# The depthwise convolution of a two-layer trunk in 32x32 instead of 64x64 tiles of TensorE

## The edit

The table `VT` is itself the weights. Each 32x32 matrix is loaded into one of the 16 tiles of the array, and consecutive matmuls go to another group of rows. A pair of quarters is 128 matmuls instead of 64, each of 32 rows, 32 weight columns and 128 moving columns. They write four banks, and the pair signals once at its end. `CW`, its 64 builds on VectorE, and the constants for them are gone; `VT` moves into the memory that `CW` had, so that its loads of blocks 0 and up are issued at other points, and the region where `WZ` 8 to 11 land is no longer shared with `VT`: their load waits for no build. The order of the evacuated channels, of the stores and of the biases follows.

```diff
-BUILD_AT = {5: 0, 6: 1, 7: 2, 8: 3}
...
-        CW = [at(f"CW{i}", [GP, ND, 64], BF16, 66048 + 16384 * i) for i in range(2)]
-        VT = [at(f"VT{i}", [GP * ND * PH], BF16, 111104 + 4096 * i) for i in range(2)]
+        VT = [at(f"VT{i}", [GP * ND * PH], BF16, 82432 + 4096 * i) for i in range(2)]
...
                 if k == 0:
                     e.wait_ge(s_ur, NTN * (j + 1))
+                    e.wait_ge(d_v[j % 2], 16 * (j // 2 + 1))
                 if qd == 0:
                     e.wait_ge(s_hn2, NBLK)
-                e.wait_ge(s_cw, qd + 1)
+                if k % 2 == 1:
+                    return
                 if qd >= 2:
-                    e.wait_ge(s_cva, GU * (qd - 1))
-                    e.wait_ge(s_cvd, qd - 1)
-                pt = Dp[CPAIR[qd % 2]]
+                    e.wait_ge(s_cva, GU * qd)
+                    e.wait_ge(s_cvd, qd)
                 for m in range(GU):
                     for d in range(ND):
-                        for h, c in ((0, 0), (1, 1), (0, 1), (1, 0)):
-                            g = 2 * GU * k + 2 * m + c
-                            ins = e.matmul(pt[64 * c:64 * c + 64, 512 * h + QV * m:512 * h + QV * (m + 1)],
-                                           lhsT=CW[j % 2][64 * h:64 * h + 64, g, d, :], rhs=UR[j % 2][64 * h:64 * h + 64, g, HQ - d:HQ - d + QV],
-                                           start=(d == 0), stop=(d == ND - 1), tile_position=(64 * h, 64 * c))
-                ins.then_inc(s_cv, 1)
+                        for c in range(CH):
+                            for r in range(CH):
+                                g = 8 * k + 4 * m + (r + c) % 4
+                                col = (r + c) % 4
+                                pt = Dp[CPAIR[r % 2]]
+                                w = VT[j % 2][PH * r:PH * r + PH, PH * (ND * g + d):PH * (ND * g + d + 1)]
+                                ins = e.matmul(pt[PH * col:PH * col + PH, 512 * (r // 2) + QV * m:512 * (r // 2) + QV * (m + 1)],
+                                               lhsT=w, rhs=UR[j % 2][PH * r:PH * r + PH, g, HQ - d:HQ - d + QV],
+                                               start=(d == 0), stop=(d == ND - 1), tile_position=(PH * r, PH * col))
+                ins.then_inc(s_cv, 2)
...
-            def build_cw(j, piece):
-                if piece == 0:
-                    e.wait_ge(d_v[j % 2], 16 * (j // 2 + 1))
-                    if j >= 2:
-                        e.wait_ge(s_cv, 4 * (j - 1))
-                n = 2 * GU * ND
-                w = CW[j % 2][:, 2 * GU * piece:2 * GU * (piece + 1)].rearrange("a g d (c p) -> a (g d) c p", c=2)
-                v = VT[j % 2][:, n * PH * piece:n * PH * (piece + 1)].rearrange("a (n p) -> a n p", p=PH)
-                e.tensor_tensor(out=w, in0=v.unsqueeze(2).to_broadcast([128, n, 2, PH]),
-                                in1=EB[:].rearrange("a (c p) -> a c p", c=2).unsqueeze(1).to_broadcast([128, n, 2, PH]),
-                                op=ALU.mult).then_inc(s_cw, 1)
...
-                    if t in BUILD_AT and (j, t) != (JC - 1, NT - 1):
-                        build_cw(j, BUILD_AT[t])
             turn(JC - 1, 0)
...
             conv_evac(JC - 2, 2)
-            build_cw(JC - 1, 3)
             conv_evac(JC - 2, 3)
...
             def load_v(j):
                 if j >= 2:
-                    e.wait_ge(s_cw, 4 * (j - 1))
+                    e.wait_ge(s_cv, 4 * (j - 1))
...
-                if b == 26:
-                    load_v(0)
             e.wait_ge(s_hn2, NBLK)
+            load_v(0)
             load_v(1)
...
-                if j + 1 < JC:
-                    load_v(j + 1)
...
                     for m, k in evac_at(j, t):
                         add_cv(4 * m + k)
-            e.wait_ge(s_cw, 4 * JC)
+                    if t == 3 and j >= 2:
+                        load_v(j)
             for jz in WZ_LATE[2]:
                 load_wz(jz, d_wzl[2])
...
-                cv = CVd[j].rearrange("p (h c) (k m s) q -> k s c p h m q", h=2, k=4, m=GU)
-                for s2 in range(2):
-                    for c in range(2):
-                        e.dma_start(out=cv[k, s2, c], in_=CVS[qd % 4][64 * s2 + PH * c:64 * s2 + PH * c + PH].rearrange("a (h m) q -> a h m q", h=2)).then_inc(d_cvs[qd % 4], 16)
+                cv = CVd[j].rearrange("p (c b) (f m s) q -> f b s p c m q", b=2, f=2, m=GU)
+                for s4 in range(CH):
+                    e.dma_start(out=cv[k // 2, k % 2, s4], in_=CVS[qd % 4][PH * s4:PH * s4 + PH].rearrange("a (c m) q -> a c m q", c=2)).then_inc(d_cvs[qd % 4], 16)
```

More of the change, by code:

```diff
@@ L195, in build_nc @@
         MASKP = at("MASKP", [PH], F32, 202288)
-        EC = at("EC", [CH], F32, 202416)
         IDB = at("IDB", [128], BF16, 202432)
-        EB = at("EB", [64], BF16, 211968)
         CST = at("CST", [1], F32, 202688)
@@ L297, in build_nc @@
         s_ur = sem("s_ur")
-        s_cw = sem("s_cw")
         s_cv = sem("s_cv")
@@ L952, in dve_program @@
             e.tensor_copy(out=SELC[:], in_=IDF[:, 0:TP])
-            e.tensor_reduce(out=EC[:], in_=IDF[:].rearrange("a (c p) -> a c p", c=CH), axis=mybir.AxisListType.X, op=ALU.add)
             e.tensor_reduce(out=MASKP[:], in_=IDF[:].rearrange("a (c p) -> a p c", c=CH), axis=mybir.AxisListType.X, op=ALU.add).then_inc(s_idx, 1)
@@ L956, in dve_program @@
             e.tensor_scalar(out=MASKP[:], in0=MASKP[:], scalar1=1.0 / DI, scalar2=None, op0=ALU.mult)
-            e.tensor_tensor(out=EB[:].rearrange("a (c p) -> a c p", c=2), in0=EC[:, 0:2].unsqueeze(2).to_broadcast([128, 2, PH]),
-                            in1=EC[:, 2:4].unsqueeze(2).to_broadcast([128, 2, PH]), op=ALU.add)
             e.memset(CST[:], -0.5).then_inc(s_cst, 1)
@@ L1367, in _prep_inputs @@
     cb = f(b_conv_b)[0].reshape(JC, CH, GP)
-    par[:, :, 6:6 + GP] = np.broadcast_to(cb.reshape(JC, 2, 2, 4, GU, 2).transpose(5, 2, 0, 3, 1, 4)[:, :, None], (2, 2, PH, JC, 4, 2, GU)).reshape(128, JC, GP)
+    par[:, :, 6:6 + GP] = np.broadcast_to(cb.reshape(JC, 2, 2, 2, GU, CH).transpose(5, 0, 3, 2, 1, 4)[:, None], (CH, PH, JC, 2, 2, 2, GU)).reshape(128, JC, GP)
     par = f(par.reshape(128, JC * NPARW))
```

## The program it belongs to

```python
D_MODEL = 1024; BATCH = 4; SEQ = 8192; D_INNER = 2048; K_CONF = 31

def mixer_short_conv(h, w_in, conv_w, conv_b, w_out):            # layer 1
    bg, cg, xv, z = jnp.split(jnp.einsum("btd,de->bte", h, w_in), 4, axis=-1)
    v = bg * causal_dwconv(cg * xv, conv_w, conv_b)
    return jnp.einsum("bte,ed->btd", jax.nn.silu(z) * v, w_out)

def mixer_conformer_conv(h, w_in, conv_w, conv_b, ln_g, ln_b, w_out):   # layer 2
    ua, ub, z = jnp.split(jnp.einsum("btd,de->bte", h, w_in), 3, axis=-1)
    u = ua * jax.nn.sigmoid(ub)
    # out[t, c] = b[c] + sum_k w[k, c] * u[t - 30 + k, c]
    v = jax.nn.silu(layernorm(causal_dwconv(u, conv_w, conv_b), ln_g, ln_b))
    return jnp.einsum("bte,ed->btd", jax.nn.silu(z) * v, w_out)
```

## Baseline

| | |
|---|---|
| median of 3 runs | 2129.51 us (2129.08 to 2129.93) |
| the profiled execution | 2133.53 us, its span 2132.5 us |
| granted TensorE clock, all cores | 0.995 to 0.997 |
| TensorE busy | 2097.3 us, 98% of the span |
| VectorE busy | 1377.6 us, 65% |
| ScalarE busy | 848.0 us, 40% |
| GpSimd busy | 339.9 us, 16% |
| TensorE's share of the chain that ended last | 96% |

### One profiled run, no edit

How to read it: one execution, slowest core, us unless ns; L and a number is a source line. 1 busy time by engine, 2 the same in 40 slices (tenths; PEclk the granted TensorE clock), 3 DMA queues, 4 the chain that set the end, 5 groups by cost and what they waited for, 6 DMA issues and landing times.

```text
span 2132.5 us, 38365 instructions; the slowest of 8 cores (2126.6 to 2132.5 us)
## 1 busy us (share of the span) xinstructions
PE 2097.3 (98%) x12616; PEld 1041.9 (49%) x12616; DVE 1377.6 (65%) x1953; ACT 848.0 (40%) x1359; POOL 339.9 (16%) x449
## 2 busy tenths in 40 slices
PE   6999999999999999999999999999999899999998
PEld 3555454545454545444444455555555344444443
DVE  5876565666566666553333377777777579888873
ACT  5641111111111111113333367676677565555541
POOL 2420000000000000000000034343333301111112
PEclk9999999999999999999999999999999999999999
DMA  7715240304242300327896255665555777776744
GB/s 220 194 51 100 58 77 21 61 18 78 42 75 43 59 19 21 84 72 199 235 246 170 50 98 112 110 120 100 102 101 107 149 194 190 168 203 182 181 129 139
DMA packets 213221, 244.03 MB, mean 114 GB/s; under 512 B 12737, under 2 KB 180705, under 8 KB 210210
## 3 DMA queue, kind: packets, MB, share of 16 engines
q1 hardware_dynamic: 194050, 163.41, 29.4%
q0 software_dynamic: 18976, 78.16, 20.2%
HBM read 202.56 MB, written 88.24 MB: 136 GB/s over the span
## 4 chain that ended last, share of the span: by engine, by line
PE 96%; DMA 2%; DVE 1%; issue 0%; ACT 0%; SPq 0%; POOL 0%; DVEq 0%; ACTq 0%; POOLq 0%
PE D L367 41%; PE D L416 21%; PE D L386 11%; PE D L497 10%; PE D L456 10%; DMA XS<-xin 2%; PE D L435 1%; DMA WZ<-wz 1%; PE D L399 1%; PE D L353 1%; PE D L489 0%; DVE XN L754 0%; ACT UR L624 0%; SPq L1259 0%; PE D L472 0%
## 5 line engine op out<-in xcount | busy, mean ns | idle before, releaser
L367 PE MATMUL D<-HN,WA 128*128 128x512 bf16 (+2 forms) x4608 | 901.9, 358 | 1.4 <-ACT HN L574 1.4
L367 PEld LDWEIGHTS D<-HN,WA 128*128 128x128 bf16 x4608 | 451.1, 98 | 440.5 <-issue 7.1
L416 PE MATMUL D<-HN,WAB 128*128 128x460 bf16 (+4 forms) x2304 | 455.1, 358 | 0.0
L416 PEld LDWEIGHTS D<-HN,WAB 128*128 128x128 bf16 x2304 | 222.6, 98 | 221.5
L456 PE MATMUL D<-HN,WZ 128*128 128x512 bf16 x1024 | 230.6, 385 | 9.5 <-DMA WZ<-wz 9.5
L386 PE MATMUL D<-WOA,GT 128*128 128x512 bf16 (+1 forms) x1056 | 233.1, 379 | 0.0
L775 DVE TENSOR_TENSOR PC<-D,XV 128x512 f32<-128x512 f32 (+2 forms) x144 | 91.5, 636 | 201.9 <-PE D L367 201.7
L784 DVE SCALAR_TENSOR_TENSOR AA<-PC,PAR,AA 128x512 f32<-128x512 f32 (+2 forms) x288 | 200.4, 696 | 30.0
L594 ACT ACTIVATE SZA<-D 128x512 f32<-128x512 f32 (+2 forms) x144 | 79.6, 553 | 329.5 <-PE D L367 329.5
L587 ACT ACTIVATE XV<-D 128x512 f32<-128x512 f32 (+2 forms) x144 | 79.6, 553 | 327.6 <-PE D L367 327.6
L1110 POOL TENSOR_TENSOR ACC<-ACC,CVS 128x1024 f32<-128x1024 f32 x64 | 154.8, 2418 | 284.0 <-ACT CVS L634 154.1
(11 more groups left out here) (97 smaller groups left out, 1651.1 us busy)
## 6 DMA issues: line engine op xcount, KB each, us to landing
CVd<-CVS SPq DMA_DIRECT2D x256, 128.0 KB, 2.6
CVB<-CVd SPq DMA_DIRECT2D x128, 256.0 KB, 4.8
XS<-xin SPq DMA_DIRECT2D x32, 512.0 KB, 5.3
XR<-xin SPq DMA_DIRECT2D x32, 512.0 KB, 6.0
H2d<-H SPq DMA_DIRECT2D x32, 512.0 KB, 7.0
OB<-H2d POOLq DMA_DIRECT2D x32, 512.0 KB, 5.1
out<-OB POOLq DMA_DIRECT2D x31, 512.0 KB, 5.0
WA<-wa POOLq DMA_DIRECT2D x15, 1024.0 KB, 14.1
```

The source lines that it names most:

```text
L367: ins = e.matmul(bank, lhsT=WA[j % 4][:, wi, kc, :], rhs=HN[:, kc, TOFF[t]:TOFF[t] + TLEN[t]], start=(kc == 0), stop=(kc == KC - 1))
L416: ins = e.matmul(bank, lhsT=WAB[j % NWAB][:, h, kc, :], rhs=b_view(j, t, HN[:, kc]), start=(kc == 0), stop=(kc == KC - 1))
```

## On the chip

The kernel now needs 0.65% more time.

The kernel after takes 2144.25 and 2144.85 us, where the kernel before took 2129.08 to 2132.03: a ratio of 1.0065, 95% interval 1.0049 to 1.0081. It is slower by about 14 us, on a forecast of 2121. Left out are two more executions (2253.75 and 2404.96 us) with one die at a lower clock, and in the experiments the stretches of cores at a granted clock of 0.81, which is why these are compared by stretches from the first pair of quarters on.

A forecast was written before the change was run, and what follows sets the result against it. The prediction took TensorE to bound the stretch, with issue binding after the change. Shorter pairs (5.4 us) and the z weight waits (3 us) sum to 8.4 us gained: 2121 us, between 2108 and 2143.

The forecast's parts named there:

- TensorE bounds the stretch and the 64 builds on VectorE are worth nothing: Convolution stretch: TensorE busy 98% of the span; VectorE's 64 builds worth nothing except where a load waits for the last.
- A pair shrinks from 1.03 to 0.86 us, since issue allows a weight load and its matmul each 6.7 ns: TensorE's pairs of quarters: 128 matmuls bound by issue, some 0.17 us less for each of 32 pairs, 5.4 us.
- The strongest rival: TensorE's pairs: load and matmul cost 16 ns whatever their size, 2.06 us a pair, 2160 us; slower was given 0.21.
- Nothing else changes on TensorE's own side: TensorE's instruction stream: unstated in the prediction, whose sum has no term for fetching instructions; no size given.
- The first wait for z weights goes and the second grows, a gain of 3 us in all: TensorE's z weight waits, 4.89 and 4.62 us: first goes as its load starts earlier, second lengthens; 3 us gained.

## Review

### Why the prediction was wrong

The kernel became slower, 2144.5 us against 2129.5, because the change doubles the number of weight loads and matmuls of the convolution from 4,096 to 8,192, and TensorE is bound there by instructions and no longer by the tiles and their columns. It pays twice. The matmuls, each with its weight load, come 8.3 ns apart where they came 14.0 ns apart, which is not twice as fast, so that 128 of them hold TensorE for 1.27 us where 64 held it for 1.03. And a pair uses up 256 instructions, as many as one fetched block, in that time, so that TensorE stands still at a block's end when the next isn't there: 5.7 us in the mean of the cores up to the z path, and 5.0 to 6.4 us more in one stop later on.

Point by point:

- *TensorE bounds the stretch and the 64 builds on VectorE are worth nothing.* Right: VectorE's busy time fell from 1377.6 to 1334.3 us, and of TensorE's waits from the first pair on only one hung on a build.
- *A pair shrinks from 1.03 to 0.86 us, since issue allows a weight load and its matmul each 6.7 ns.* This is the step that failed, in sign: a pair takes 1.27 us. The 6.7 ns were read from twelve starts in the first 40 ns of a pair, and the time from the last matmul's start to the next projection's was left out of the sum. Measured, the first start to the 128th takes 1.04 us (8.3 ns for each once the first 32 are through) and the way to the projection 0.21 us more in the median; each of the two makes about half of the error of 0.41 us. Instead of 0.17 us less a pair has 0.24 us more, 7.7 us for the 32 pairs where 5.4 were to be won. That the four 64x64 tiles and not issue set the spacing before was right: there the matmuls start in fours, 3 ns apart, and each four 46 ns after the last. And that issue and not the streams binds in 32x32 tiles was right: with half the columns a pair still takes 1.22 us, and with half the matmuls 0.71.
- *The strongest rival was 16 ns for each matmul whatever its size, 2.06 us a pair.* Also too coarse: the spacing is 8.3 ns against 14.0, but not half, and the doubled count asked for just that. It is no matter of the tile's size either: splitting each matmul of the kernel before into two of 64 columns, in 64x64 tiles, gave the same distances (64 starts within 0.52 us, against 0.51 in 32x32 tiles). A pair took 1.54 us there, because 0.29 us stand between its two quarters, at semaphore instructions that the changed kernel doesn't have.
- *Nothing else changes on TensorE's own side.* Never said, but the sum rests on it, and it is the second step that failed: instructions have to be fetched. With the kernel before, no core has an "issue" gap up to the z path; after, there are 5 to 9; with the convolution matmuls split in two in the old tiles, 9 to 13; with half the matmuls in the new tiles, none there, and later on at most one on a core. All 56 gaps over 0.5 us up to the z path are multiples of 256 of TensorE's records apart, within one, and like the eight long ones behind it each ends 1.1 to 1.6 us after a packet of 16,384 bytes of instructions has landed. A wait for data or for banks would keep to neither. With the pairs spread into halves 1.6 us apart the gaps fell to a mean of 3.0 us and did not go, and with a 2 MB load moved away from the longest stop it fell from 5.7 to 3.1 us, from one matmul's start to the next.
- *The first wait for z weights goes and the second grows, a gain of 3 us in all.* This held: with only that build moved up in the kernel before, the first wait, 4.6 us in the mean of the cores, was all but gone, the second grew from 2.7 to 4.0, and 3.6 us were won by the timed runs, 5.1 by the profiled ones. In the kernel after, TensorE waits for neither: the long stop stands ahead of the second wait, and the last z weights land during and behind it.

In sum: from the first pair of quarters to the end the profiled kernel after takes 907.2 us in the mean of its cores, and the kernel before with only the freed load takes 891.8, so the new convolution itself costs about 15 us. The forecast had it gain 5.4. Against the kernel before it is 10.3 us more: 7.7 of the longer pairs and 11.2 of stops, less 7.3 of waits for z weights and 1.4 behind the last pair, where the clock is no longer lowered by the second wait, add up to 10.2.

The Trainium skill, in "TensorE: Matmul & The Clock Gate", section "Measured speedup vs the span model", states about 4 ns of issue overhead for each tile's matmul. The 8.3 ns measured here are for two instructions, a weight load and a matmul; if each takes half, that is 4.2 ns, and the two are close. No run here takes the two apart.

What stays open: why a fetch starts as late as it does. In the 5.01 us stop the packet began 2.7 us in, with the DMA engines 95% busy up to there; in another, of 3.53 us, 1.1 us in, with 96% up to its start and 12% behind. Of the eleven gaps over 2 us ten stand in such traffic and one, of 2.5 us, in none; of the 53 shorter ones the DMA engines' other work around them has a share of 0.04 in the mean. So traffic goes with the long stops, and is not all of it. What sets the 8.3 ns was not taken apart either; half the columns or larger tiles hardly move it.

### What to carry to other kernels

Cutting small matmuls finer pays only while columns bound them: compute both the streams and the number of instructions, and take the spacing from a whole steady stretch, with its entry and its end, not from the first starts of a burst. Hundreds of short TensorE instructions in a row also have to be fetched; "issue" gaps inside a run of matmuls that wait for nothing, at a constant count of instructions from one another, are the sign. A load that waits on a buffer's last reader can be worth more than the work taken away with it: here one build placed earlier won 3.6 to 5.1 us, and on the other 63 no wait of TensorE hung.

### What the runs showed of the hardware

- TensorE's instructions come in packets of 16,384 bytes, one for about 256 of its records; in the kernel after they took 0.9 to 3.1 us each, 1.0 in the median, and TensorE went on 1.1 to 1.6 us after the landing of one that it stood for. A pair of 256 weight loads and matmuls in 1.27 us outruns them when a block ends late in it. One of 128 in 0.71 us did not as long as the pairs stood in projections without pause; among the z path's first projections three of eight cores stood still for 1.0 to 1.2 us even so.
- A weight load with its matmul, in turn over the tiles, comes about every 8 ns in a steady run: 64 starts take 0.51 us with 32x32 tiles and 128 columns, 0.48 with 64 columns, 0.52 with 64x64 tiles and 64 columns. With 64x64 tiles and 128 columns they take 0.88.
- A stop costs more than itself, through the clock. In the 5.01 us stop the granted clock fell, and it was half for the first 5 us behind it (columns: stretch, its length, busy time and count of PE, PEld, DVE, ACT and POOL, granted clock, DMA share, GB/s):
```profile
1700.60:1705.50 4.90, 0.00 (x0) 0.00 (x0) 0.00 (x0) 0.00 (x0) 0.11 (x1) 0.86 0.96 336
1705.95:1710.90 4.95, 4.95 (x27) 1.80 (x13) 1.29 (x2) 2.40 (x9) 2.34 (x1) 0.50 0.70 144
1710.90:1713.60 2.70, 2.70 (x13) 1.07 (x11) 1.22 (x1) 2.70 (x5) 2.07 (x1) 1.00 0.52 119
```
  The granted 0.50 is the lower of the two levels, 1.2 GHz. TensorE stood still for 5 us before it, and the clock fell while it did (0.86 in the mean of the first row). The 24 projection matmuls behind this stop took 7.81 us, where 24 at the full clock took 5.39 in the kernel before. The waits for z weights in the kernel before were followed by such a stretch too: the granted clock was 0.50 from 1682.72 to 1685.30 us, and the 24 matmuls after the first of them took 6.67 us.
